# Scaling after the product in the router and the gate, and the per-layer input projected ahead of the experts

## The diff under test

In words: the second norm's root is no longer put into `hn` ahead of the transposition. `h` itself is transposed, and the root multiplies the logits, and in a second place the high and low parts of the tokens. The third norm's root becomes the scale of the sigmoid. The low parts move from GpSimd to VectorE, per tile. The position counts are taken in four matmul instructions instead of sixteen (a float32 matmul is two). Dispatch begins per tile. The first expert's gate and up matmuls read `mTs` directly, without `copy_x`. The per-layer input is loaded during attention, transposed within the output projection, and projected around route(1); its weights have a buffer `w_proj` of their own, its result lies in `hn`. At the start the constants other than the identity, and the small tables, are loaded later.

```diff
@@ -334,7 +333,7 @@
         used[0] = 3 * SLOT
         mTs = part(KD * (NSLOT + BLK)).rearrange("p (k s) -> p k s", k=KD)
-        pin = part(TT * PLE).rearrange("p (t n) -> p t n", t=TT)
+        pin = hnf[:, 0:TT * PLE].rearrange("p (t n) -> p t n", t=TT)
         pT = part(TT * PLE).rearrange("p (k t) -> p k t", k=2)
         used[0] = 3 * SLOT
...
@@ -353,6 +352,7 @@
         inrow = ocf[:, 1536:1536 + 4 * P].rearrange("p (c t n) -> p c t n", c=2, t=TT)
         tok = sb("tok", [P, 2, TT * D], F32R)
+        w_proj = sb("w_proj", [P, 2, D])
         pdt = sb("pdt", [P, TT * NSLOT], F32R)
         table = sb("table", [P, 1])
...
             for t in range(TT):
                 sp.dma_start(h[:, t, :], x[0, t * P:(t + 1) * P, :]).then_inc(loaded[f"x{t}"], 16)
-            sp.dma_start(cst[:, :], const).then_inc(loaded["const"], 16)
+            sp.dma_start(ident, const[:, C_ID:C_ID + P]).then_inc(loaded["ident"], 16)
             def load(layer, kind):
                 item = ITEM[layer, kind]
...
@@ -601,12 +600,19 @@
                     if layer and kind == "z1":
                         block_over(s_y, end, 2 - REGIONS)
                     load(layer, kind)
+                    if layer == 0 and kind == "z0":
+                        sp.dma_start(cst[:, C_TRI:NCONST], const[:, C_TRI:NCONST]).then_inc(loaded["const"], 16)
+                if layer:
+                    sp.wait_ge(*s_pj.at(layer - 1))
+                sp.dma_start(w_proj[:, :, :], w_ple_proj[layer].rearrange("(p k) n -> p k n", k=2)).then_inc(
+                    loaded["proj"], 16)
+                sp.wait_ge(*s_hT.at(layer))
+                sp.dma_start(pin, p[layer, 0].rearrange("(t p) n -> p t n", p=P)).then_inc(loaded["ple"], 16)
                 sp.wait_ge(weights_used, ITEM[layer, "experts"])
                 for e in range(REGIONS):
                     load_gu(layer, e, e)
                     load_down(layer, e, e)
-                sp.dma_start(pin, p[layer, 0].rearrange("(t p) n -> p t n", p=P)).then_inc(loaded["ple"], 16)
                 sp.wait_ge(*s_ctl.at(layer))
                 rounds_, before = round_counts(sp)
...
@@ -716,8 +721,6 @@
                 nc.gpsimd.memset(mTs[:, :, NSLOT:NSLOT + BLK], 0.0).then_inc(s_pad.sem, 1)
-                pool.wait_ge(*s_th.at(l))
-                nc.gpsimd.tensor_tensor(tok_hl[1], hn[:, :, :], tok_hl[0].bitcast(F32), ALU.subtract).then_inc(s_tl.sem, 1)
                 tile_roots(l, 2)
...
-            act.dma_start(per_part[:, :], by_part).then_inc(loaded["gain"], 16)
-            small = ROWS_ROPE + ROWS_DIFF + ROWS_BIAS
-            act.dma_start(per_feat[:, :], by_feat[0:small].partition_broadcast(P)).then_inc(loaded["small"], 16)
-            act.dma_start(vmf[:, 0:ROWS_LAM], by_feat[small:small + ROWS_LAM].partition_broadcast(P)).then_inc(
-                loaded["small"], 16)
+            gains_ = COLS_GAIN + COLS_NORM
+            act.dma_start(per_part[:, 0:gains_], by_part[:, 0:gains_]).then_inc(loaded["gain"], 16)
+            def later_loads():
+                small = ROWS_ROPE + ROWS_DIFF + ROWS_BIAS
+                act.dma_start(per_feat[:, :], by_feat[0:small].partition_broadcast(P)).then_inc(loaded["small"], 16)
+                act.dma_start(vmf[:, 0:ROWS_LAM], by_feat[small:small + ROWS_LAM].partition_broadcast(P)).then_inc(
+                    loaded["small"], 16)
+                act.dma_start(per_part[:, gains_:], by_part[:, gains_:]).then_inc(loaded["small"], 16)
...
+            def token_high(l, t):
+                act.wait_ge(*s_rs.at(l, TT + t + 1))
+                act.activation(tok_hl[0][:, t, :], h[:, t, :], ACT.Copy, scale=rstd[:, t:t + 1]).then_inc(s_th.sem, 1)
             def evac(l, n_, t):
                 act.wait_ge(*s_tr.at(l, 4 * n_ + 2 * t + 2))
...
                 square(l, 1, 0)
                 square(l, 1, 1)
-                norm_tile(l, 1)
+                act.wait_ge(*s_pTt.at(l))
+                act.activation(pT.rearrange("p k t -> p (k t)"), PS[:, 2, :], ACT.Copy).then_inc(s_pTc.sem, 1)
                 square(l, 1, 2)
                 evac(l, 2, 0)
+                token_high(l, 0)
                 square(l, 1, 3)
                 evac(l, 2, 1)
-                act.wait_ge(*s_hn1.at(l, 2))
-                act.activation(tok_hl[0], hn[:, :, :], ACT.Copy).then_inc(s_th.sem, 1)
+                token_high(l, 1)
                 act.wait_ge(*s_ra.at(l, 1))
                 act.activation(rt["ge"][:, :, :], rt["gd"][:, :, :], ACT.Exp).then_inc(s_re.sem, 1)
+                def proj_copy(j):
+                    act.wait_ge(*s_pj.at(l, j + 1))
+                    act.activation(hn[:, j // 2, (j % 2) * CB:(j % 2 + 1) * CB], PS[:, PROJ_BANK[j], :],
+                                   ACT.Copy).then_inc(s_pjc.sem, 1)
+                for j in range(3):
+                    proj_copy(j)
                 act.wait_ge(*s_ra.at(l, 2))
                 act.activation(rt["e2"][:, :, :], rt["dm"][:, :, :], ACT.Exp).then_inc(s_re.sem, 1)
+                proj_copy(3)
                 act.activation(table[:, :], cst[:, C_G4:C_G4 + 1], ACT.Silu)
                 for k in range(1, KD, 2):
+                    if k == KD - 1:
+                        act.wait_ge(*s_ctl.at(l))
+                        rounds_, before = round_counts(act)
                     act.wait_ge(*s_disp.at(l, k + 1))
                     act.activation(mTs[:, k, 0:NSLOT], PS[:, DISP_BANK[k], :], ACT.Copy,
                                    scale=g_in[:, l, 2, k:k + 1]).then_inc(s_da.sem, 1)
-                act.wait_ge(*s_ctl.at(l))
                 act.wait_ge(*s_dv.at(l))
                 act.wait_ge(*s_da.at(l))
                 act.wait_ge(*s_pad.at(l))
-                rounds_, before = round_counts(act)
                 def copy_x(j, buf):
...
-                copy_x(0, 0)
                 copy_x(1, 1)
                 for r in range(REGIONS):
                     expert(before, 0, r, first=True)
...
@@ -920,7 +944,6 @@
                 square(l, 2, 0)
                 square(l, 2, 1)
                 square(l, 2, 2)
-                norm_tile(l, 2)
                 square(l, 2, 3)
                 evac(l, 3, 0)
                 evac(l, 3, 1)
@@ -928,7 +951,9 @@
                 def sigmoid(j):
                     act.wait_ge(*s_gt.at(l, j + 1))
-                    act.activation(sig[:, j, :], PS[:, j, :], ACT.Sigmoid).then_inc(s_sg.sem, 1)
+                    act.wait_ge(*s_rs.at(l, 2 * TT + j // 2 + 1))
+                    act.activation(sig[:, j, :], PS[:, j, :], ACT.Sigmoid,
+                                   scale=rstd[:, j // 2:j // 2 + 1]).then_inc(s_sg.sem, 1)
                 following = l + 1 < DEPTH
                 sigmoid(0)
...
@@ -1228,9 +1253,8 @@
                 add_out(2)
                 evac(l, 2, 0)
                 add_out(3)
+                evac(l, 2, 1)
                 mean(l, 1, 1)
-                norm_tile(l, 1)
-                evac(l, 2, 1)
                 R = {k: v if k[-1] in "12" and k[:-1] in ("oh", "i", "s", "w") else v[:, :, :] for k, v in rt.items()}
@@ -1240,9 +1264,12 @@
                 def wide(v, n):
                     return v.broadcast_to([P, TT, n])
-                dve.wait_ge(*s_rl.at(l))
-                link(tt(R["lg"], PS[:, 4, 0:TT * (NG + NE)].rearrange("p (t n) -> p t n", t=TT),
-                        bias[:, l, :].unsqueeze(1).broadcast_to([P, TT, NG + NE]), ALU.add))
+                for t in range(TT):
+                    dve.wait_ge(*s_rl.at(l, t + 1))
+                    dve.wait_ge(*s_rs.at(l, TT + t + 1))
+                    ins = stt(out=rt["lg"][:, t, :], in0=PS[:, 4 + t, 0:NG + NE],
+                              scalar=rstd[:, t:t + 1], in1=bias[:, l, :], op0=ALU.mult, op1=ALU.add)
+                link(ins)
                 lgg, lge = rt["lg"][:, :, 0:NG], rt["lg"][:, :, NG:NG + NE]
                 link(red_(R["gmax"], lgg, AX.X, ALU.max))
...
                 link(tt(R["Mpre"], R["t1"], R["t2"], ALU.add))
-                tt(Mp[:, :], rt["Mpre"][:, 0, :], rt["Mpre"][:, 1, :], ALU.add)
-                tt(R["M"], R["oh1"], R["oh2"], ALU.add).then_inc(s_M.sem, 1)
+                tt(Mall[:, 0::2, :], rt["Mpre"][:, 0:1, :].broadcast_to([P, 2, NE]),
+                   rt["Mpre"][:, 1:2, :].broadcast_to([P, 2, NE]), ALU.add)
+                link(tt(R["M"], R["oh1"], R["oh2"], ALU.add))
+                tt(Mall[:, 1, :], Mall[:, 0, :], rt["M"][:, 0, :], ALU.add)
+                tt(Mall[:, 3, :], rt["M"][:, 0, :], rt["M"][:, 1, :], ALU.add).then_inc(s_M.sem, 1)
+                for t in range(TT):
+                    dve.wait_ge(*s_th.at(l, t + 1))
+                    stt(out=tok_hl[1][:, t, :], in0=h[:, t, :], scalar=rstd[:, t:t + 1],
+                        in1=tok_hl[0][:, t, :].bitcast(F32), op0=ALU.mult, op1=ALU.subtract).then_inc(s_tl.sem, 1)
                 dve.wait_ge(*s_re.at(l, 2))
                 link(red_(R["gs"], R["ge"], AX.X, ALU.add))
...
```

(169 more changed lines are left out.)

8 lines of the change are left out of this document (2 added, 6 removed).

## The computation

```python
for i in range(DEPTH):
    a = rms_norm(h, attn_norm[i])
    z = a @ w_in[i]
    ...
    h = h + jnp.concatenate([o_mla, o_diff], axis=-1) @ w_out[i]
    m = rms_norm(h, ffn_norm[i])
    h = h + hierarchical_moe(m, w_group[i], b_group[i], w_router[i], b_router[i],
                             w_gate[i], w_up[i], w_down[i])
    gate = jax.nn.sigmoid((rms_norm(h, ple_norm[i]) @ w_ple_gate[i]).astype(jnp.float32)).astype(h.dtype)
    h = h + gate * (p[i] @ w_ple_proj[i])          # p[i]: 256 x 256, w_ple_proj[i]: 256 x 1024
```

## Where the time went without the edit

| | before |
| --- | --- |
| median of 3 runs | 931.78 us |
| profiled execution / its span | 930.68 / 928.9 us |
| busy: TensorE, VectorE, ScalarE, GpSimd | 90%, 35%, 28%, 7% |
| layer 0, output projection's last 8 us (152 to 160): clock granted to TensorE | 1.00 |
| layer 0, routing, 163 to 185 and 185 to 190: clock | 0.50, 0.50 |
| layer 0, dispatch 190 to 195, first expert 199 to 205: clock | 1.00, 0.72 |
| layer 0, route(1): start, busy | 166.55, 3.60 us |
| layer 0, GpSimd's low parts (L720): start, busy | 168.28, 4.50 us |
| layer 0, first expert's gate and up matmuls (L1711): start, busy | 199.05, 5.36 us |
| layer 0, experts' last stretches 425 to 432 and 432 to 442: clock | 0.76, 0.83 |

### One profiled run, no edit

One profiled execution on the slowest core, in us unless ns is written; L12 is line 12 of the kernel. 1 busy time (PEld: TensorE's weight loads), 2 busy tenths in 40 slices (PEclk: granted clock), 3 DMA queues, 4 the chain that ended last, 5 costly groups with the idle time before them and its releaser, 6 DMA issues.

```text
span 928.9 us, 13541 instructions
## 1 busy us (share of the span) xinstructions
PE 836.8 (90%) x4710; PEld 472.7 (51%) x4710; DVE 321.3 (35%) x851; ACT 263.4 (28%) x610; POOL 66.0 (7%) x67
## 2 busy tenths in 40 slices
PE   3999989489999999998999899885899999999898
PEld 2445854365555555443444368554555555554443
DVE  0554841552222222223123458217322222222232
ACT  2212631223222232223220246131322223222231
POOL 0333000100000000000032210011000000000000
PEclk9999989589999999998999989895999999999999
DMA  9550000949999999999035200039599999999911
GB/s 341 190 181 1 1 1 21 419 163 406 417 418 418 419 418 418 418 416 387 4 129 200 91 1 1 1 132 417 206 418 417 418 418 417 418 418 418 407 73 46
DMA packets 55634, 243.86 MB, mean 263 GB/s; under 512 B 3888, under 2 KB 6448, under 8 KB 38960
## 3 DMA queue, kind: packets, MB, share of 16 engines
q1 hardware_dynamic: 54896, 242.40, 65.2%
q10 hardware_dynamic: 704, 1.03, 0.3%
HBM read 242.36 MB, written 1.05 MB: 262 GB/s over the span
## 4 chain that ended last, share of the span: by engine, by line
PE 73%; DVE 7%; SPq 7%; DMA 7%; issue 3%; ACT 2%; ACTq 0%; POOL 0%; DVEq 0%; POOLq 0%
PE PS L1711 19%; PE PS L1482 12%; PE PS L1743 10%; PE PS L1647 6%; PE PS L1799 6%; PE PS L1755 6%; PE PS L1456 5%; DMA ring<-in_w_up 5%; SPq L572 4%; PE PS L1693 2%; PE PS L1792 2%; DMA ring<-in_w_in 2%; SPq L576 1%; PE PS L1490 1%; SPq L516 1%
## 5 line engine op out<-in xcount | busy, mean ns | idle before, releaser
L1711 PE MATMUL PS<-ring,aT 128*64 128x256 f32 x2048 | 234.5, 382 | 12.9 <-ACT aT L892 6.8
L1711 PEld LDWEIGHTS PS<-ring,aT 128*64 128x64 f32 x2048 | 147.5, 138 | 116.9 <-issue 46.3
L1743 PE MATMUL PS<-ring,ocat 128*64 128x512 f32 x512 | 126.3, 615 | 0.0
L1482 PE MATMUL PS<-ring,aT 128*128 128x512 f32 (+1 forms) x256 | 109.0, 582 | 11.3 <-issue 4.5
L1381 DVE TENSOR_TENSOR ocat<-ocat,PS 128x128 f32<-128x128 f32 x64 | 18.4, 288 | 208.9 <-ACT ocat L907 205.9
L1755 PE MATMUL PS<-pdt,tok 64*128 64x512 f32 x512 | 77.4, 421 | 7.8 <-DVE tok L1393 7.8
L1482 PEld LDWEIGHTS PS<-ring,aT 128*128 128x128 f32 x256 | 48.3, 193 | 69.2 <-issue 62.1
L897 ACT ACTIVATE pdt<-PS,aT 128x512 fp32r<-128x512 f32 x64 | 44.0, 688 | 117.0 <-PE PS L1743 117.0
L903 ACT ACTIVATE ocat<-PS 128x256 f32<-128x256 f32 x64 | 24.6, 384 | 184.1 <-PE PS L1711 184.1
L1755 PEld LDWEIGHTS PS<-pdt,tok 64*128 64x128 f32 x512 | 43.9, 186 | 38.4 <-issue 23.1
L1390 DVE SCALAR_TENSOR_TENSOR pdt<-PS,aT,pdt 128x512 fp32r<-128x512 f32 x64 | 48.1, 751 | 29.0 <-ACT pdt L897 29.0
(11 more groups left out here) (259 smaller groups left out, 799.0 us busy)
## 6 DMA issues: line engine op xcount, KB each, us to landing
ring<-in_w_gate SPq DMA_DIRECT2D x64, 1024.0 KB, 15.7
ring<-in_w_up SPq DMA_DIRECT2D x64, 1024.0 KB, 17.7
ring<-in_w_down SPq DMA_DIRECT2D x64, 1024.0 KB, 18.1
ring<-in_w_in SPq DMA_DIRECT2D x6, 2048.0 KB, 14.2
ring<-in_w_out SPq DMA_DIRECT2D x4, 2048.0 KB, 8.8
ring<-in_w_ple_gate SPq DMA_DIRECT2D x4, 2048.0 KB, 22.7
ring<-in_w_in SPq DMA_DIRECT2D x2, 1664.0 KB, 17.0
ring<-in_w_ple_proj SPq DMA_DIRECT2D x2, 1024.0 KB, 15.4
```

What stands on the lines that cost most here:

```text
L1482: ins = mm(PS[:, b, 0:n], aT[:, k, t * P:(t + 1) * P], w[:, k, :], start=(k == 0), stop=(k == KD - 1))
L1711: ins = mm(PS[half * BLK:(half + 1) * BLK, GU_BANK, 0:FF], xt[:, r % 2, k, :], w[half][:, k, :], start=(k == 0), stop=(k == KD - 1))
L1743: ins = mm(PS[half * BLK:(half + 1) * BLK, Y_BANK, :], hT[:, r % 2, k, :], w[:, k, half * CB:(half + 1) * CB], start=(k == 0), stop=(k == ...
```

## Forecast, written ahead of the run

TensorE, busy 90% of the span, was poorly used in two stretches per layer, the first a serial chain over four engines. Savings of 2 x 9.5 + 2 x 4 + 2 = 29 us gave 903 us, range 894 to 914.

## Timing with the edit

The kernel now needs 2.9% less time.

The changed kernel takes 904.25 us, the median of 4 runs (902.86 to 908.57), against 931.95 us (931.66 to 933.26) for the kernel before on the same occasion: a ratio of 0.971 with a 95% interval of 0.967 to 0.974. It is faster by 27.7 us. The profiled execution took 902.86 us, with a span of 901.1.

The account below looks back on a forecast made before the run.

Parts of the forecast that it names:

- 2 x 9.5: Routing, from output projection to first expert, both layers: 3.7 + 2.0 + 0.9 + 1.4 + 0.7 + 0.8 = 9.5 us saved per layer.
- Logits sooner by 3.7 us: Routing: route(1) no longer waits for the second tile's root and scaling; logits ready near 166.5 instead of 170.2.
- The VectorE step rt_gd freed of GpSimd's subtraction beside it, 2.0 us: Routing: rt_gd, 2.16 us, lies beside GpSimd's low-part subtraction, which goes; 2.0 us saved per layer.
- position matmuls saved but spent on the low parts, 0: Routing: sixteen position matmuls become four, but VectorE makes the low part in two passes, some 2.7 us; about 0.
- dispatch after one tile's mask, 0.9: Routing: dispatch starts after the first tile's mask, 1.2 us less 0.3 for small additions, per layer.
- Handover to the first expert block 2.1 us: Behind dispatch: ScalarE's reads and copy_x (3.0) leave, TensorE's reads (1.6) enter: 1.4; no last-evacuation wait: 0.7 us.
- its higher clock 0.8: First expert behind dispatch: runs at a higher TensorE clock, 0.8 us saved per layer.
- Dispatch was left at 10 us: Routing: dispatch starts near 178.5 instead of 185.12, its length left at 10 us.
- End of a layer, 4 us each: Before the gate: 8.7 us of projection leave, 4.6 us of other work stand instead; 4 us saved per layer.
- The lower clock ahead of the gate: End of a layer: a lower clock may take 1 us of the gain there.
- Start, 2 us: Start of the kernel: first weights, landing at 16.35 behind constants, go ahead of them; 2 us if the normalisation is ready.
- Expert weights shift with the rest: Expert stage: weights stream throughout and restart when the first expert is done, so they shift with it.

## Afterwards

### Why the prediction was right, and where its steps were off

Forecast were 903 us (894 to 914); 904.25 us was measured. The main cause is the routing between the output projection and the experts: it became 10.7 us shorter in layer 0 and 8.1 in layer 1, 18.8 of the 27.8 us by which the profiled span shrank. The forecast for it was 2 x 9.5. Its serial chain was shortened at three places, by about as much at each: the last logit comes 3.8 and 3.0 us sooner, dispatch 3.2 us sooner behind it in both layers, and the first expert block 3.8 and 3.1 us sooner behind dispatch. Against that stands a new wait of 1.7 and 1.5 us behind the first block. So the total came nearer than its terms: the last of the three places was sized too small and the new wait was missed, and these two errors nearly cancel.

**Logits sooner by 3.7 us, by leaving out the wait for root and scaling and by a higher clock: held.** The last logit comes 6.7 us behind the last output-projection matmul, before the change it was 10.5 and 9.7. With the root put back ahead of the router alone it came at 8.2 us in layer 0, with the clock at 1.00, and at 11.1 in layer 1, where the clock fell to 0.50 during the same 1.3 us wait. So the wait costs 1.5 us and the clock up to 2.9 more. With the projection alone put back at the end of the layer, the clock fell ahead of the second tile's logits too, and the routing took 1.6 and 2.1 us more. The Trainium skill, page "TensorE: Matmul & The Clock Gate", section "What's actually happening", calls the two levels the idle and the busy state and the granted ratio binary. By that rule, the traces agree: in the changed kernel the 0.74 of 171 to 175 us is 1.00 up to 172.6 and 0.50 from 173.4 on, and 175 to 177 shows 0.50, 180 to 182 shows 1.00.

**The VectorE step rt_gd freed of GpSimd's subtraction beside it, 2.0 us; position matmuls saved but spent on the low parts, 0; dispatch after one tile's mask, 0.9: the sum held, the credit for moving the low parts to VectorE did not.** From the last logit to dispatch it took 15.0 us and now takes 11.8, so 3.2 us against 2.9 forecast. rt_gd took 2.16 us and now takes 0.17. But with the low parts back on GpSimd, tile by tile, on top of the root ahead of the router, that stretch took 9.9 and 9.4 us, and that kernel was 2.4 us faster than the same one with the low parts on VectorE. What cost 2 us before was one subtraction of 4.5 us over both tiles that started late, at 168.3, and lay across VectorE's step. On VectorE the low parts stand in the chain: from its last step ahead of the position matmuls to the first one behind them VectorE takes 3.3 us with them and 0.9 without. The Trainium skill, page "SBUF — State Buffer", section "🔬 SBUF: two separate sides", says that a VectorE operation with two SBUF inputs and a GpSimd operation that reads SBUF take a common port pair in turn, each for a whole instruction. By that rule, the trace agrees: in that run rt_gd, which reads two SBUF tiles, ended at 168.79 and GpSimd's instruction at 168.77, 0.77 us instead of 0.17.

**Handover to the first expert block 2.1 us, its higher clock 0.8: the handover was sized too small, and a new wait took back about as much.** The forecast took 3.0 us of ScalarE's register reads and copy_x and 0.7 of waiting for the last evacuation off the chain, and put 1.6 us of TensorE's own register reads onto it. Those 1.6 us did not show: the block used to start 3.8 and 3.3 us behind the end of dispatch and now starts within 0.1 us of it. The block's 5.4 us became 3.7 in layer 0; in layer 1 it was 3.7 before. But TensorE then waits 1.7 and 1.5 us for the placement that VectorE computes behind its last evacuation, so from the first block to the second it takes 7.5 us in both layers as before in layer 0, and 1.7 us more than before in layer 1. This step was missed: the chain's last link is now VectorE's arithmetic and not the first block. With copy_x alone put back the routing took 3.0 and 3.2 us more: that wait was gone, but the block, after 3.4 us of idle TensorE, took 5.4 us again. Dispatch was left at 10 us and took 10.3 and 9.7.

**End of a layer, 4 us each: held, but the projection alone is not what was won.** The gate starts 4.2 and 3.6 us behind the last combining matmul (4.6 forecast), and the whole end shrank by 4.3 and 4.6 us. The lower clock ahead of the gate, for which 1 us was set aside, took 1.4 us of the gate in layer 0 and nothing in layer 1. With the root alone put back ahead of the gate's transposition, the kernel took 915.19 us and the end 40.1 and 38.1 us, against 39.3 and 36.8 before the change: 8.7 us of projection less, and no gain. Before the change the first scaled tile was ready at 436.7 us while the projection ran on until past 439, so it had covered the root's chain. With the projection alone put back at the end, the kernel took 913.91 us and the end 37.9 and 38.0: without the other half the root in the sigmoid brings nothing to speak of either. The two parts pay only together.

**Start, 2 us: somewhat more.** The first weight matmul starts 3.6 us earlier. With the constants and tables alone loaded first again it started 3.2 us later.

**Expert weights shift with the rest: held.** The expert stretch took 226.0 and 225.8 us before, 225.7 and 226.7 after.

**Not foreseen:** layer 1's attention took 148.3 us instead of 146.1. Four transpositions of the per-layer input stand in it now, 0.5 us; one group of sixteen weight matmuls took 8.80 us instead of 7.10, with the clock at 0.50 in a part of it where it had been 1.00 throughout. That the total came so near is luck in part: this loss stands against the surplus at the start and at the ends, and the trace of the changed kernel, its fastest run (902.86 us), is the shortest of seven kernels up to layer 0's last output-projection matmul.

### What to carry to other kernels

Work that is moved out of a busy tail only pays if what it had covered goes too: look for the chain that ran beneath it before moving it. Work put into a gap of TensorE can pay twice: it leaves the place where it stood, and the operations behind the gap keep the full clock (1.6 and 2.1 us of routing here). A short wait costs a little or three times as much (1.5 or 4.4 us here), by whether the clock falls in it. Where a wait is taken out, look for what the next engine still has to deliver: here a new wait of 1.5 to 1.7 us came up behind the one that went. Before moving an operation off an engine that disturbs a neighbour, try to split it and start it earlier where it is.

### What the runs showed of the hardware that was not expected

The clock's fall does not come at the same point of equal code. With the root put back ahead of the router, the same 1.3 us wait left the clock at 1.00 in layer 0 and found it at 0.50 in layer 1 of one execution. Up to layer 0's last output-projection matmul TensorE's code is the same in the changed kernel and in five of the variants with a part taken back, and the stretch ended between 156.6 and 160.1 us, although the first weight matmul started within 0.5 us in all of them. Part of that is the clock: from 68 to 72 us it was 1.00 in the changed kernel and 0.57 in the variant with the projection back at the end. So a difference of two or three microseconds in a stretch that a change doesn't touch says nothing of the change, and single parts are best read from the stretch that they act on.
